# Hybrid encoder layer on one core: the second MLP product by halves of k-tiles, and a new order of VectorE's work around it

**Profile.** How to read it: one execution, slowest core, us unless ns; L and a number is a source line. 1 busy time by engine, 2 the same in 40 slices (tenths; PEclk the granted TensorE clock), 3 DMA queues, 4 the chain that set the end, 5 groups by cost and what they waited for, 6 DMA issues and landing times.

```text
span 2531.0 us, 37840 instructions
## 1 busy us (share of the span) xinstructions
PE 2511.5 (99%) x14835; PEld 2282.9 (90%) x14835; DVE 1540.5 (61%) x2264; ACT 1086.2 (43%) x1756; POOL 312.1 (12%) x519
## 2 busy tenths in 40 slices
PE   8999999999999999999999999999999999999999
PEld 6888888888888888888888888899999999999998
DVE  4200256557557665765543353988878877668988
ACT  5211345355527543653353244633333333333664
POOL 3210111110111020111010011011111210000000
PEclk9999999999999999999999999999999999999999
DMA  5222123322333241334253333244444762442203
GB/s 182 88 80 83 46 63 37 118 77 30 52 99 86 45 90 47 85 37 118 76 213 108 106 108 117 66 153 136 140 132 149 278 233 94 161 150 101 88 1 92
DMA packets 194674, 263.48 MB, mean 104 GB/s; under 512 B 15848, under 2 KB 153648, under 8 KB 194512
## 3 DMA queue, kind: packets, MB, share of 16 engines
q0 software_dynamic: 42416, 162.39, 21.1%
q1 hardware_dynamic: 150240, 98.33, 13.2%
q10 hardware_dynamic: 1856, 0.53, 0.1%
HBM read 182.88 MB, written 78.13 MB: 103 GB/s over the span
## 4 chain that ended last, share of the span: by engine, by line
PE 51%; DVE 2%; issue 0%; DMA 0%; ACT 0%; ACTq 0%; DVEq 0%; SPq 0%
PE banks L1818 7%; PE banks L1819 6%; PE banks L1820 6%; PE banks L1374 5%; PE banks L1375 5%; PE banks L1376 5%; PE banks L1741 5%; PE banks L1743 5%; PE banks L1742 5%; DVE x_pieces_f L2942 0%; PE banks L1856 0%; DVE x_pieces L2948 0%; PE banks L1698 0%; PE banks L1643 0%; PE banks L1627 0%
## 5 line engine op out<-in xcount | busy, mean ns | idle before, releaser
L1374 PE MATMUL banks<-act_hi,w_hi 128*128 128x512 f32 (+1 forms) x1728 | 629.6, 364 | 0.0
L1376 PE MATMUL banks<-act_hi,w_lo 128*128 128x512 f32 (+1 forms) x1728 | 612.5, 354 | 0.0
L1375 PE MATMUL banks<-act_lo,w_hi 128*128 128x512 f32 (+1 forms) x1728 | 612.0, 354 | 0.0
L1376 PEld LDWEIGHTS banks<-act_hi,w_lo 128*128 128x128 f32 x1728 | 325.9, 189 | 46.9
L1374 PEld LDWEIGHTS banks<-act_hi,w_hi 128*128 128x128 f32 x1728 | 326.8, 189 | 42.0
L1375 PEld LDWEIGHTS banks<-act_lo,w_hi 128*128 128x128 f32 x1728 | 326.9, 189 | 41.2
L1818 PE MATMUL banks<-op,ring 128*128 128x320 f32 x1088 | 337.1, 310 | 1.5 <-issue 1.5
L1820 PE MATMUL banks<-op,ring 128*128 128x320 f32 x1088 | 336.2, 309 | 0.0
L1819 PE MATMUL banks<-op,ring 128*128 128x320 f32 x1088 | 336.2, 309 | 0.0
L1818 PEld LDWEIGHTS banks<-op,ring 128*128 128x128 f32 x1088 | 204.2, 188 | 2.2 <-issue 2.2
L1819 PEld LDWEIGHTS banks<-op,ring 128*128 128x128 f32 x1088 | 204.2, 188 | 0.3 <-issue 0.2
(11 more groups left out here) (395 smaller groups left out, 4885.0 us busy)
## 6 DMA issues: line engine op xcount, KB each, us to landing
operand_scratch<-work POOLq DMA_DIRECT2D x112, 320.0 KB, 2.7
op_f<-operand_scratch POOLq DMA_DIRECT2D x28, 1280.0 KB, 6.4
w_raw<-in_w_in_dram SPq DMA_DIRECT2D x56, 512.0 KB
w_raw<-in_w_mlp_dram SPq DMA_DIRECT2D x48, 512.0 KB, 5.4
values_scratch<-val_out POOLq DMA_DIRECT2D x50, 256.0 KB, 2.3
val_raw<-in_w_in_dram SPq DMA_DIRECT2D x10, 1024.0 KB, 7.9
work<-gate_scratch POOLq DMA_DIRECT2D x16, 640.0 KB, 6.0
gate_scratch<-work POOLq DMA_DIRECT2D x15, 640.0 KB, 7.0
```

Source lines behind the costliest of these rows:

```text
L1374: nc.tensor.matmul(out, wh, rh, start=first and k == 0, stop=False, skip_group_check=True)
L1375: nc.tensor.matmul(out, wh, rl, start=False, stop=False, skip_group_check=True)
L1376: mm = nc.tensor.matmul(out, wl, rh, start=False, stop=k == kt - 1, skip_group_check=True)
```

**Starting point.**

- median of three runs: 2532.31 us
- the profiled execution, own time: 2532.8 us
- its span in the profile: 2531.0 us
- TensorE matmuls (PE) busy: 2511.5 us, 99%
- weight loads (PEld), beside the matmuls: 2282.9 us, 90%
- VectorE (DVE) busy: 1540.5 us, 61%
- ScalarE (ACT) busy: 1086.2 us, 43%

**Reference program.**

```python
h2 = rms_norm(x, norm_mlp_g)
x = x + jnp.square(jax.nn.relu(h2 @ w_mlp1)) @ w_mlp2      # w_mlp1: 1024 x 4096, w_mlp2: 4096 x 1024
...
hp = rms_norm(x, norm_ple_g)
x = x + jax.nn.sigmoid(hp @ w_ple_gate) * (p[i] @ w_ple_proj)
```

**Patch.** In the second product, the first of the four products of each operand (`h % 4 == 0`) goes by halves of k-tiles: it starts when the operand's first low half is there, runs k-tiles 0 and 1 of both column halves, waits for the second low half, and runs k-tiles 2 and 3. Its matmuls are the same in number and shape. On VectorE, the sum for the first weight of the second product stands ahead of the first operand's low halves, and that weight's low part between them. In the first product, the low part of a weight that is a single block stands ahead of the additions of the product before (`added`) instead of behind them, from the second round on.

```diff
@@ -1794,7 +1794,7 @@
                 kg, p, m = second(h)
                 o = h // 4
                 pe.wait_ge(vw_low, h + 2)
-                pe.wait_ge(op_low, 2 * o + 3)
+                pe.wait_ge(op_low, 2 * o + (2 if h % 4 == 0 else 3))
                 if kg == GROUPS and m in (1, 7, 4, 5):
                     pe.wait_ge(c_copied, gate_copy({1: 2, 7: 6, 4: 7, 5: 4}[m], p))
                     if m == 5 and p < 2:
@@ -1810,9 +1810,11 @@
                 w = ring[ring_of(h)]
                 hi, lo = op_high_part(o), op_x_part(o)
                 opens = m in ((2, 1, 5) if kg == GROUPS else (7, 5, 6, 1))
-                for j in range(2):
+                for q, j in ((0, 0), (0, 1), (1, 0), (1, 1)) if h % 4 == 0 else ((None, 0), (None, 1)):
                     out = bank[2 * p + j][:, 0:320]
-                    for a in range(4):
+                    if (q, j) == (1, 0):
+                        pe.wait_ge(op_low, 2 * o + 3)
+                    for a in range(4) if q is None else (2 * q, 2 * q + 1):
                         wh, wl = w[:, 0, a * P:a * P + P], w[:, 1, a * P:a * P + P]
                         xh, xl = hi[:, a, 320 * j:320 * j + 320], lo[:, a, 320 * j:320 * j + 320]
                         nc.tensor.matmul(out, wh, xh, start=opens and a == 0, stop=False, skip_group_check=True)
@@ -3174,9 +3176,12 @@
                     piece_low(3, 3)
                     weight_low(2)
                     dve.wait_ge(mm_done, slab_chunks(N_D) + 1)
+                early = 0 < g and g + 2 < PRODUCTS and not unsplit(g + 2) and len(weight_parts(product(g + 2)[2])) == 1
+                if early:
+                    weight_low(g + 2)
                 if g:
                     added(g - 1)
-                if 0 < g and g + 2 < PRODUCTS and not unsplit(g + 2):
+                if 0 < g and g + 2 < PRODUCTS and not unsplit(g + 2) and not early:
                     weight_low(g + 2)
                 if g:
                     finals(g - 1)
@@ -3192,11 +3197,11 @@
                 for q in {11: (0, 1), 12: (2,), 13: (3,)}.get(g, ()):
                     turned_sum(0, q)
                 if g == PRODUCTS - 2:
+                    v_weight_sum(0)
                     op_low_made(0, 0)
+                    v_weight_low(0)
                     op_low_made(0, 1)
-                    v_weight_sum(0)
                     v_weight_sum(1)
-                    v_weight_low(0)
                 if g == PRODUCTS - 1:
                     v_weight_low(1)
 
```

**Predicted.** TensorE was taken to bound both products. From 2532.3 us, 1.4 us was to go at the second product's start, with next to nothing from the first: 2530.9 us, range 2529.3 to 2533.2.

**After the run.** The edit cost 0.82% of the run time.

| | before | after |
|---|---|---|
| median | 2532.81 us (6 runs) | 2554.12 us (6 runs) |
| span in the profile | 2531.0 us | 2552.8 us |

The ratio is 1.0082, with a 95% interval of 1.0072 to 1.0092: 21.3 us slower, where 1.4 us faster was forecast. The instructions are as many as before (37840), and so are the matmuls (14835); VectorE's busy time even falls from 1540.5 to 1538.0 us.

What follows compares the result with a forecast made beforehand.

Steps and rivals of the forecast that it cites:

- VectorE's 14.0 us of waits for single weights: First product: 16 VectorE waits for a single weight's high part; if all reached TensorE, 2544.9 us; given little chance.
- TensorE was taken as the bound: Both products: TensorE busy 399.17 of 400 us and all 480 us, VectorE 337 and 374; only TensorE's idle moments winnable.
- The earlier low parts were given next to nothing to win: First product: TensorE loses under 1 us in 400, so moving weights' low parts forward gains next to nothing.
- 1.4 us were to come from the second product: Second product's start: TensorE's waits of 0.40 and 1.10 us shrink, 1.4 us in all, not 1.5.
- were taken to follow each other in about 3 us: Second product's first operand: sum, first half and weight low part take about 3 us; the 0.40 us wait goes.

**Why the prediction was wrong.**

**The cause.** The kernel became 21.3 us slower (2532.81 to 2554.12 us) because VectorE runs its instructions in order, and the low part of a single weight was put ahead of additions that were ready. With only that part of the change the kernel took 2553.56 us; with only the other part, 2532.78 us. The low part needs ScalarE's high part, and for the first weight of each pair (a round of seven products) this needs a transfer of 5.4 us that VectorE itself lets start (by the sum for the pair's seventh weight). Ahead of the additions VectorE stands still there for 3.27 us, where it stood 1.17 us behind them. With the changed order kept, and that weight's transfer issued one product sooner by itself (half as large), the wait fell to 1.32 us and the kernel took 2532.84 us, as before the change. So the loss needs this transfer's place in VectorE's own loop. It also needs both early low parts: with the first weight's alone the kernel took 2536.05 us, though the wait for the transfer stayed.

**The step that failed: if all of VectorE's 14.0 us of waits for single weights reached TensorE, 14.0 us would be lost, and as banks have several products of slack, little of it would.** It failed in two ways. The waits were priced as the trace before had them, with the additions already done in that time. Moved ahead, they grow: over the first product from 14.9 to 62.1 us, by 47.2 us for 21.3 us of loss. Much of this could have been read before: the high part of such a weight was ready at 1838.28 us, while VectorE had come to the additions at 1835.46, a wait of 2.8 us for one that was shown as 1.17. And the slack was looked for in the wrong place. The banks were never in the way: 12.7 of the 12.8 us for which TensorE idles in the first product end with a low part of a weight, and none with an addition.

**TensorE was taken as the bound, with VectorE busy for 337 of 400 us.** That left 63 us idle, as if all of them were room. Only the waits for TensorE are room: 29.1 us in the 12.0 pairs between 1665 and 1960 us, 2.4 us per pair. Nearly all of the rest was VectorE waiting for ScalarE, which fills its time as work does. Per pair, the waits for ScalarE went from (13.6 + 9.0) / 12.0 = 1.9 us to (52.7 + 14.5) / 11.4 = 5.9 us. Of the 4.0 us more, the room covers 2.4, and VectorE's busy time per pair fell by 0.4 us (from 20.1 to 19.7); a pair went from 24.64 to 25.94 us (two like instructions of VectorE, one pair apart). The kernels tried between the two show where the room ends:

| early low parts | VectorE waits for ScalarE, us per pair | it waits for TensorE, us per pair | kernel, us |
|---|---|---|---|
| none (before) | 1.9 | 2.4 | 2532.81 |
| the third weight's | 3.4 | 0.8 | 2534.04 |
| both, the transfer sooner | 3.8 | 0.5 | 2532.84 |
| the first weight's | 5.0 | 0 | 2536.05 |
| both (the change) | 5.9 | 0 | 2554.12 |

**The earlier low parts were given next to nothing to win.** That was right: with the transfer moved they cost nothing and gained nothing (ratio 1.0001, 0.9992 to 1.0011), as TensorE was busy for all of the stretch already.

**1.4 us were to come from the second product, from its waits of 0.40 us at the first operand and 1.10 us at the second.** Half right. The wait at the second operand went, as forecast. The one at the first did not: the sum that was put first had to wait until its weights landed, 3.65 us, which the old order had filled with the operand's low halves. The sum, one low half and the weight's low part were taken to follow each other in about 3 us, without this wait. With this part of the change alone TensorE waits 1.24 us at the first operand and 0.47 us ahead of the second weight where it waited 0.40 + 1.10, and the kernel is where it was (ratio 1.0000, 0.9990 to 1.0009). It is the same mistake at another place: an instruction was moved forward as if its inputs were there.

**The handover.** 3.8 us of the loss are a longer wait of TensorE between the two products. The load of the second product's first operand is issued behind stores that wait for VectorE's late sums, and TensorE starts 3.8 us after it has landed (start, us, what, in the chain of waits of the changed kernel):

```profile
1996.07 12.22 DMA op_f<-operand_scratch
...
2012.10 0.58 PE banks L1820
```

In the kernel with the early low parts alone the first product ended 12.9 us late and not 17.7, but this wait was 7.35 us and not 4.22; the total was nearly the same. There TensorE started 6.3 us after the load had landed (2004.09 us), as both low halves and the first weight's sum stood ahead of it. So the new order of the second product saved 2.5 us of this wait in the changed kernel, which the run of that part alone could not show. Why the first product lost less there was not followed up; the transfer of the loop took a median of 5.0 us there, 5.4 us in the changed kernel and 4.5 us before, and why it differs is not shown.

The Trainium skill's page "DMA: Bandwidth & Descriptors", section "Rules for kernel authors", says to issue a transfer early, compute, and wait on its semaphore late. This case's traces agree: waiting for the same transfer two additions sooner cost VectorE 3.27 us and not 1.17, and with the transfer issued one product sooner the kernel lost nothing.

What stays open: the earlier transfer was not tried with the old order, nor apart from its halved size.

**What to carry to other kernels.**

Before an instruction is moved forward on an engine, look when its last input is there, not how long it waits at its old place: the wait shown there is what is left after the work in front of it. Count as slack only the idle time of that engine that ends with the bottleneck engine (here 2.4 us of 4.3 us of waits per pair); its waits for other helpers are part of its load, until what they wait for is moved. And follow the inputs to their start: where the engine itself lets a transfer begin, a wait for it closes a loop that can set the pace of a stretch that looks bound by TensorE.

**What the runs showed of the hardware.**

Between 1590 and 2490 us of the changed kernel the granted clock fell at one place: after TensorE's idle 4.22 us the next twelve matmuls of 128x320 started 0.27 us apart at a granted clock of 0.50, the lower of its two levels, before they went back to 0.147 us at 1.00. After the idle 7.35 us of the kernel with the early low parts alone, 14 matmuls took 3.60 us at 0.51. The sixteen waits of 0.36 to 1.27 us inside the first product did not have this: the stretch shows 1.00 throughout. The Trainium skill's page "TensorE: Matmul & The Clock Gate", Part 1, has the clock at two levels, the lower one after idling, and the traces agree. Here it cost 1.5 us of 21.8.
